# Prefix norms ahead of the scans, a second value buffer, and float32 sums of squares on GpSimd for two ffn and two final norms

**Profiler page.** One profiled execution on the slowest core, in us unless ns is written; L12 is line 12 of the kernel. 1 busy time (PEld: TensorE's weight loads), 2 busy tenths in 40 slices (PEclk: granted clock), 3 DMA queues, 4 the chain that ended last, 5 costly groups with the idle time before them and its releaser, 6 DMA issues.

```text
span 1035.8 us, 17515 instructions; the slowest of 8 cores (1029.8 to 1035.8 us)
## 1 busy us (share of the span) xinstructions
PE 948.0 (92%) x4746; PEld 454.6 (44%) x4837; DVE 450.7 (44%) x720; ACT 393.3 (38%) x752; POOL 458.9 (44%) x462
## 2 busy tenths in 40 slices
PE   4788787888999988899999999999999999999995
PEld 1244543453454544444444444444444444444453
DVE  3668529434757758555553133222211111111446
ACT  2557334346355563745653112111111111111343
POOL 1636149156365964678812544232333333332210
PEclk9899899999999988899999999999999999999998
DMA  8999830281320032034009610009002200000224
GB/s 206 256 207 204 137 59 1 100 208 30 95 71 1 19 146 42 1 91 73 1 2 156 94 36 1 1 9 155 1 1 43 40 1 1 1 1 1 82 83 163
DMA packets 17318, 72.94 MB, mean 70 GB/s; under 512 B 2640, under 2 KB 4816, under 8 KB 13136
## 3 DMA queue, kind: packets, MB, share of 16 engines
q0 software_dynamic: 5184, 32.70, 18.9%
q1 hardware_dynamic: 12048, 39.13, 11.7%
HBM read 89.85 MB, written 14.68 MB: 101 GB/s over the span
## 4 chain that ended last, share of the span: by engine, by line
PE 75%; DVE 7%; ACT 6%; issue 5%; DMA 4%; POOL 2%; DVEq 0%; another core or an unknown queue 0%; ACTq 0%; SPq 0%; POOLq 0%
PE psum L372 29%; PE psum L761 20%; PE psum L717 4%; PE psum L621 4%; PE psum L611 3%; PE psum L387 2%; PE psum L533 2%; DMA sb_wreg<-w_out 2%; PE psum L484 2%; PE psum L361 2%; PE psum L426 1%; PE psum L813 1%; POOL sb_scr L1729 1%; DVE sb_scr L1269 1%; DMA sb_wreg<-w_in 1%
## 5 line engine op out<-in xcount | busy, mean ns | idle before, releaser
L372 PE MATMUL psum<-sb_scr,sb_wreg 128*128 128x512 bf16 x1234 | 290.8, 386 | 9.0 <-ACT sb_scr L1030 3.5
L1408 DVE TENSOR_TENSOR sb_xt<-sb_xt,psum 128x512 f32<-128x512 f32 x184 | 124.4, 686 | 321.2 <-PE psum L761 266.4
L1936 POOL TENSOR_TENSOR sb_scr<-sb_scr 128x512 bf16<-128x512 f32 x128 | 132.5, 1039 | 254.8 <-ACT sb_scr L1192 254.8
L1192 ACT ACTIVATE sb_scr<-psum 128x512 f32<-128x512 f32 x128 | 76.4, 597 | 348.6 <-PE psum L372 324.0
L372 PEld LDWEIGHTS psum<-sb_scr,sb_wreg 128*128 128x128 bf16 x1264 | 123.9, 99 | 158.7 <-issue 19.6
L761 PE MATMUL psum<-sb_scr,sb_wreg 128*128 128x512 bf16 x720 | 161.6, 379 | 1.0
L1238 DVE SCALAR_TENSOR_TENSOR sb_scr<-sb_xt,sb_gains,psum 128x512 bf16<-128x512 f32 x128 | 87.0, 741 | 70.5 <-ACT psum L852 70.5
L761 PEld LDWEIGHTS psum<-sb_scr,sb_wreg 128*128 128x128 bf16 x736 | 72.0, 98 | 87.3 <-issue 1.7
L1717 POOL TENSOR_TENSOR sb_scr<-sb_xt 128x512 bf16<-128x512 f32 (+1 forms) x72 | 77.2, 1098 | 47.0 <-PE psum L361 39.5
L387 PE MATMUL psum<-sb_wreg,sb_scr 128*128 128x512 bf16 x252 | 57.5, 379 | 4.1 <-ACT sb_scr L880 3.8
L621 PE MATMUL psum<-sb_wreg,sb_scr 128*128 128x512 bf16 x248 | 59.7, 389 | 0.9 <-issue 0.3
(11 more groups left out here) (155 smaller groups left out, 1138.4 us busy)
## 6 DMA issues: line engine op xcount, KB each, us to landing
sb_wreg<-w_ff POOLq DMA_DIRECT2D x12, 1024.0 KB, 13.6
sb_xt<-xp SPq DMA_DIRECT2D x16, 512.0 KB, 7.6
sb_xt<-x SPq DMA_DIRECT2D x16, 512.0 KB, 13.4
y<-sb_xt SPq DMA_DIRECT2D x16, 512.0 KB, 3.1
sb_scr<-w_ff POOLq DMA_DIRECT2D x4, 1024.0 KB, 20.5
sb_wreg<-w_in POOLq DMA_DIRECT2D x3, 1024.0 KB, 28.4
sb_wreg<-w_in POOLq DMA_DIRECT2D x4, 512.0 KB, 8.9
sb_wreg<-w_xk POOLq DMA_DIRECT2D x2, 1024.0 KB, 18.7
```

The source lines that it names most:

```text
L372: ins = pe.matmul(bank[b], w[:, kc, c0:c0 + 128], src[:, kc, :], start=(kc == 0), stop=(kc == 7))
L1192: a.activation(out=rtmp[i % 3], in_=bank[b], func=AF.Relu).then_inc(s_relu, 1)
L1408: v.tensor_tensor(x[:, dc, :], x[:, dc, :], bank[b], ALU.add).then_inc(s_res, 1)
L1936: p.tensor_tensor(uT[c % 2][:, fc, :], r, r, ALU.mult).then_inc(s_u, 1)
```

**Starting point.**

| what | value |
|---|---|
| time, median of 3 runs | 1040.38 us (1038.97 to 1041.43) |
| the profiled execution's own time | 1037.37 us |
| its span, slowest core | 1035.8 us |
| PE busy | 948.0 us (92%) |
| DVE, ACT, POOL busy | 450.7, 393.3, 458.9 us |
| chain that ended last, share of PE | 75% |
| POOL, float32 multiply 128x512 (L1729) | 1039 ns mean |
| POOL, float32 add 128x512 (L1729) | 1267 ns mean |

**Reference program.**

```python
def rmsnorm(x, g):
    xf = x.astype(jnp.float32)
    y = xf * lax.rsqrt(jnp.mean(xf * xf, axis=-1, keepdims=True) + EPS)
    return (y * g.astype(jnp.float32)).astype(x.dtype)
...
    # S_t = diag(f_t) S_(t-1) + k_t v_t^T, o_t = S_t^T q_t
    h = rmsnorm(x, norm_mix_g[l])
    q_pre, f_pre, i_pre, g_pre, p = jnp.split(jnp.einsum('bsd,de->bse', h, w_in[l]), split_at, axis=-1)
    f = lb + (1.0 - lb) * jax.nn.sigmoid(f_pre); log_f = jnp.log(f); k = 1.0 - f
    o = hgrn2_chunkwise(silu(q_pre), k, i_pre, log_f)
    o_a = rms(o) * hgrn_norm_g * silu(g_pre)
    o_b = multiscale_pool(p, w_pool[l], pool_scale[l])
    x = x + concat(o_a, o_b) @ w_out
    hq = rmsnorm(x, norm_x_g[l]); hm = rmsnorm(mem, norm_mem_g[l])
    x = x + attention(hq, hm) @ w_xo
    hf = rmsnorm(x, norm_ffn_g[l])
    u = jnp.square(jax.nn.relu(hf @ w_ff1)); x = x + u @ w_ff2
return rmsnorm(x, final_norm_g)
```

**Change tried.** The prefix changes its order: the norm of P1 comes before the scans of P0 on VectorE, and half of P1's squares move from ScalarE to VectorE. On ScalarE the rsqrt of a prefix norm moves (after the tanh of the tile, and after a copy of kdT), and copies of v and kdT change places with logarithms and exponentials. vtok and kdT get a second buffer for the prefix, and the first tile's second pair of logarithms one of its own. The norm of M goes ahead of a scan, and the last prefix states are placed among the value products of the memory. The norms F2, F3, Z0 and Z1 join SUMMED: GpSimd forms their sums in float32 before the first squares of u (F2), or behind the squares of u of a step (F3, Z0, Z1), and one matmul each is left.

```diff
 NI = {n: i for i, n in enumerate(NORMS)}
-SUMMED = ("X1", "X2", "X3", "F0", "F1")
+SUMMED = ("X1", "X2", "X3", "F0", "F1", "F2", "F3", "Z0", "Z1")
 SQ4 = ("m2", "m3", "X0")
...
         kdp = [kd, view(40, 2048, BF16, "p (h t) -> p h t", h=2)]
+        kdTp = [kdT, view(42, 2048, BF16, "p (h n k) -> p h n k", h=2, n=4)]
+        vtokp = [vtok, view(44, 4096, BF16, "p (n c) -> p n c", n=4)]
         def unit(off):
...
         def lb_of(i, p):
-            return Lb0 if i == 0 and p else Lb
+            return Lb0 if i in (-4, 0) and p else Lb
+
+        def kdT_of(T, p):
+            return kdTp[p] if T < 4 else kdT
+
+        def vtok_of(T):
+            return vtokp[T % 2] if T < 4 else vtok
         def spread(ap, n, w):
...
                 if kc == 0 and nb_before(n):
...
                 if n[0] == "Z":
-                    pe.wait_ge(s_sqz, 8 * int(n[1]) + kc + 1)
+                    pe.wait_ge(s_sqz, kc + 1)
                 elif n == "P0":
...
                 elif n == "P1" and kc % 2:
-                    pe.wait_ge(s_sq0a, 4 + kc // 2 + 1)
+                    pe.wait_ge(s_sq0d, 4 + kc // 2 + 1)
                 else:
...
             def sums_one(n):
-                need_hT(nb_before(n))
+                if nb_before(n):
+                    need_hT(nb_before(n))
                 pe.wait_ge(s_sq, sq_n(n, 7))
...
                 for hh in range(2):
...
                     for n in range(4):
-                        ins = pe.matmul(bank[b][:, 128 * hh:128 * hh + 128], kdT[:, hh, n, :],
-                                        vtok[:, n, 128 * h:128 * h + 128], start=(n == 0), stop=(n == 3))
+                        ins = pe.matmul(bank[b][:, 128 * hh:128 * hh + 128], kdT_of(T, p)[:, hh, n, :],
+                                        vtok_of(T)[:, n, 128 * h:128 * h + 128], start=(n == 0), stop=(n == 3))
                 ins.then_inc(full[b], 1)
...
             need_hT("M")
-            def kv_proj(nm, w, place0):
-                for jp in range(4):
+            def kv_proj(nm, w, place0, jps=range(4)):
+                for jp in jps:
                     if jp % 2 == 0:
...
             kd_T(3, 0, "P")
-            kv_proj("xv", xv_w, 2)
+            kv_proj("xv", xv_w, 2, (0, 1))
+            prefix_states(3, 0)
             kd_T(3, 1, "P")
-            prefix_states(3, 0)
+            kv_proj("xv", xv_w, 2, (2, 3))
             prefix_states(3, 1)
...
                 src = hT[m % 2]
-                bb = [take(("p", m, g), "G", (s_pb, 4 * m + g + 1)) for g in range(3)]
+                ring_of = "G" if m else "P"
+                bb = [take(("p", m, g), ring_of, (s_pb, 4 * m + g + 1)) for g in range(3)]
                 for kc in range(8):
...
                         if kc == 7:
                             ins.then_inc(full[bb[g]], 1)
-                proj(("p", m, 3), "G", (s_pb, 4 * m + 4), w, 384, src)
+                proj(("p", m, 3), ring_of, (s_pb, 4 * m + 4), w, 384, src)
             def scores(m, h, name):
...
                 if c < 15:
                     for fc in range(8):
                         ff1(c + 1, fc, "F")
-                        if c < 2:
-                            sums(f"F{c + 2}", fc)
+                        if c < 2 and fc == 4 * c + 1:
+                            sums_one(f"F{c + 2}")
                 if c < 15:
                     for dc in range(8):
                         ff2(c, dc)
-                        if c > 12 and dc < 4:
-                            sums(f"Z{c - 13}", 2 * dc)
-                            sums(f"Z{c - 13}", 2 * dc + 1)
+                        if c > 12 and dc == 1:
+                            sums_one(f"Z{c - 13}")
             def ff2_half(half, d2):
...
             def sums_half(half, d2):
                 if d2 == 0:
                     need_hT(("Z1", "Z2")[half])
-                pe.wait_ge(s_sqz, 24 + 4 * half + d2 + 1)
+                pe.wait_ge(s_sqz, 8 + 4 * half + d2 + 1)
                 for j in range(2):
...
                 for h in (2 * p, 2 * p + 1):
...
                     if T < 4:
-                        if 4 * T + h >= 2:
+                        if T:
                             a.wait_ge(s_scan, 4 * T + h - 1)
...
             def copy_v(T, n):
                 b = wait_full(("v", T, n))
-                if T and T <= 4:
-                    wait_full(("pf", T - 1, 1))
+                if T == 1:
+                    a.wait_ge(s_scan, 4)
+                elif T and T <= 4:
+                    wait_full(("pf", T - 2, 1))
                 elif T:
                     wait_full(("ob", T - 5, 3))
-                a.copy(vtok[:, n, :], bank[b]).then_inc(s_va, 1)
+                a.copy(vtok_of(T)[:, n, :], bank[b]).then_inc(s_va, 1)
             def kdT_copy(T, p):
                 b = wait_full(("kdT", T, p))
-                if 2 * T + p > 0:
+                if T > 4 or (T == 4 and p):
                     pT, pp = (T, 0) if p else (T - 1, 1)
-                    wait_full(("pf", pT, pp) if pT < 4 else ("st", pT - 4, 2 * pp + 1))
-                a.copy(kdT.rearrange("p h n k -> p (h n k)"), bank_bf[b]).then_inc(s_kdT, 1)
+                    wait_full(("st", pT - 4, 2 * pp + 1))
+                elif T:
+                    wait_full(("pf", T - 1, p))
+                a.copy(kdT_of(T, p).rearrange("p h n k -> p (h n k)"), bank_bf[b]).then_inc(s_kdT, 1)
             a.wait_ge(s_set, 1)
...
             for h in range(4):
                 tanh_f(0, h)
+            rs("P1")
             ln_f(0, 0)
-            for kc in range(1, 8, 2):
-                a.wait_ge(x_in[1][kc // 2], 16)
-                a.activation(out=sq_at("P1", kc), in_=xt[:, 1, kc, :], func=AF.Square).then_inc(s_sq0a, 1)
             ln_f(0, 1)
-            rs("P1")
-            exps_prefix(0, 0)
-            exps_prefix(0, 1)
             for T in range(1, 4):
                 for h in range(4):
...
                 if T == 1:
+                    exps_prefix(0, 0)
+                    exps_prefix(0, 1)
                     copy_v(0, 0)
                     copy_v(0, 2)
-                if T < 3:
-                    rs(f"P{T + 1}")
+                kdT_copy(T - 1, 0)
+                rs(f"P{T + 1}" if T < 3 else "M")
                 ln_f(T, 0)
-                kdT_copy(T - 1, 0)
+                copy_v(T, 0)
                 kdT_copy(T - 1, 1)
                 ln_f(T, 1)
-                copy_v(T, 0)
                 copy_v(T, 2)
-                if T == 3:
-                    rs("M")
                 exps_prefix(T, 0)
...
             for jp in (0, 2):
+                if jp == 2:
+                    kdT_copy(3, 1)
                 b = wait_full(("xv", jp))
                 a.copy(flat(vT, jp), bank[b]).then_inc(s_kva, 1)
-            kdT_copy(3, 1)
             def copy_stage():
...
                 if c < 2:
                     rs(f"F{c + 2}")
+                if c == 15:
+                    final_squares(2)
                 if c > 12:
-                    final_squares(c - 13)
                     rs(f"Z{c - 13}")
...
             def copy_v(T, n):
                 b = wait_full(("v", T, n))
-                if T and T <= 4:
-                    wait_full(("pf", T - 1, 1))
+                if T == 1:
+                    v.wait_ge(s_scan, 4)
+                elif T and T <= 4:
+                    wait_full(("pf", T - 2, 1))
                 elif T:
                     wait_full(("ob", T - 5, 3))
-                v.tensor_copy(vtok[:, n, :], bank[b]).then_inc(s_vd, 1)
+                v.tensor_copy(vtok_of(T)[:, n, :], bank[b]).then_inc(s_vd, 1)
             for i in range(2):
...
             v.tensor_scalar(small[:, 12:16], small[:, 0:4], -0.25, 0.75, ALU.mult, ALU.add).then_inc(s_sm, 1)
+            for kc in range(1, 8, 2):
+                v.wait_ge(x_in[1][kc // 2], 16)
+                v.tensor_tensor(sq_at("P1", kc), xt[:, 1, kc, :], xt[:, 1, kc, :], ALU.mult).then_inc(s_sq0d, 1)
             v.wait_ge(s_set, 3)
...
                 for h in (2 * p, 2 * p + 1):
                     v.wait_ge(s_ln, 4 * T + h + 1)
-                    v.tensor_tensor_scan(out=Dp[h], data0=ones512, data1=Lb[:, h % 2, :], initial=0.0, op0=ALU.mult,
+                    v.tensor_tensor_scan(out=Dp[h], data0=ones512, data1=lb_of(T - 4, p)[:, h % 2, :], initial=0.0, op0=ALU.mult,
                                          op1=ALU.add).then_inc(s_scan, 1)
...
                 ins.then_inc(s_ext, 1)
-            def steps(q):
-                for h in range(4):
+            def steps(q, hs=range(4)):
+                for h in hs:
                     b = wait_full(("pf", q, h // 2))
...
                 norm(f"P{T}", xt[:, T % 3], hT[T % 2], kcs)
+            norm_prefix(1)
             scans_prefix(0, 0)
             scans_prefix(0, 1)
-            norm_prefix(1)
             kd_prefix(0, 0)
...
             scans_prefix(3, 0)
+            norm("M", memT, hm)
             copy_v(3, 1)
...
             steps(2)
-            norm("M", memT, hm)
```

(19 more changed lines are left out.)

**Effect.** The kernel now needs 1.3% less time.

| kernel | time, median us | ratio to the kernel before (95% interval) |
|---|---|---|
| before | 1039.89 | |
| changed | 1025.84 | 0.9872 (0.9840 to 0.9904) |

A forecast was written before the change was run, and what follows sets the result against it. TensorE, busy 92% of the span with 75% of the chain of waits, was taken as the bound. 1040.4 - 7 (matmuls) - 10 (prefix) = 1023.4; predicted 1023.5 us, range 1016.5 to 1031.

The forecast's parts named there:

- prefix term: In the prefix, earlier norm of P1 and moved states together take off 10 us, an estimate between 6 and 14.
- 28 matmuls against ones: In the ffn and at the end, four norms each lose seven of eight matmuls; with a 1.70 us wait, about -7 us.
- GpSimd's longer work hides: GpSimd's added multiplies and adds, 17 us a norm around squares of u, hide behind six psum banks and three relu buffers.
- A wait of 8 us at each norm: Strongest way to a slower kernel: float32 sums block squares of u at four norms, giving 1055 us; slower 0.03.
- The first wait: In the prefix, the norm of P1 moves ahead of the scans to near 31.5 us, cutting TensorE's wait by 5.6 us.
- Part given back in tiles 2 and 3: Part of the 5.6 us is lost in tiles 2 and 3, where ScalarE copies before forming the norm.
- Regained at the norm of M: The part lost in tiles 2 and 3 returns at M, whose norm stood last on VectorE; TensorE waited 5.00 us.
- The last prefix states among the memory's value products: States put between the value products remove about 3 us more before 136.38 us.
- The weights land well before use: In the prefix the DMA engines are full, but the weights were expected to arrive well before use.

**Why the prediction held, with a prefix term too large.**

The change made the kernel 13.3 us faster (ratio 0.9872), against 17 us forecast. Two separate causes make it. The four float32 sums on GpSimd alone, put into the kernel before, gave 6.4 us (4.0 to 9.0, ratio 0.9938), as TensorE lost 28 matmuls. The new order of the prefix alone gave 4.4 us (2.3 to 6.3, ratio 0.9958).

- **28 matmuls against ones, 7 us forecast.** Right, 6.4 us alone. The stage from the first ff2 product to the half tiles fell from 406.9 to 401.2 us, both with the old prefix and with the new one.
- **GpSimd's longer work hides.** Nearly so. The sums of F3, Z0 and Z1 delay squares of u, but TensorE did not wait for those. The sum of F2 ahead of the first squares of u did cost something: a relu on ScalarE waited 9.91 us for GpSimd, ScalarE's norm of F1 stands behind the relus, VectorE's norm and residuals behind that, and an output product of the attention waited 1.51 us for a residual. That is nearly the 1.70 us that TensorE had waited for GpSimd's squares of F2 before and that the forecast counted as gained. A wait of 8 us at each norm, named as the way to a slower kernel, did not occur.
- **The first wait, 5.6 us.** The wait for the norm of P1 was the right place, the size was not. The f products of P1 began 4.1 us earlier instead of 5.6. The norm was to start near 31.5 us and started at 34.49. The half of P1's squares that moved to VectorE ran into GpSimd's half, and its last two took 5.09 us instead of 2 x 0.69. That delayed the sums by 1.2 us at most, as GpSimd's own half ended only at 30.07 and VectorE's at 31.24. ScalarE then loaded a function table for 1.28 us ahead of the norm's two activations. The estimate had no term for it: before, such a load ended at 30.10, ahead of the logarithms, and none stood at the norm. With the norm of P1 put behind the scans again, the f products of P1 start 6.6 us later and the kernel takes 5.1 us more (0.9921), so most of a delay at this place reaches the end.
- **Part given back in tiles 2 and 3.** The direction was right, the size not: from P1's f products to the end of the prefix tiles 9.3 us were lost, +5.2 against -4.1. With GpSimd's squares of P2 and P3 cut to 8 of 512 columns and the norm ahead of the copy of kdT, the kernel is 21.7 us faster than before, 8.4 us more than the change itself, and the stretch from P1's f products to the end of the prefix tiles is 69.0 us again (68.1 before, 77.1 changed, medians of the cores' own stretches). Either edit alone changed no time clear of noise (0.9869 and 0.9872), but took 2.1 and 3.2 us off this stretch. So the two causes are that squares of GpSimd stretch VectorE's scans, a pair from 2.33 to as much as 3.91 us, and that the copy stands ahead of the norm on ScalarE, 1.6 us in tile 2 (23.9 to 22.3 us for it) and 2.3 us in tile 3. A long single wait of TensorE, 5.33 us, adds a lower granted clock (0.59) for the products behind it; with both edits that wait is 2.07 us and the clock stays at 1.00.
- **Regained at the norm of M.** This step failed. The wait of 5.00 us is gone, but the norm itself started hardly earlier, at 109.1 us in the median of the cores, before at 110.2, since all ahead of it was later. TensorE came to the end of the prefix tiles 5.2 us late, as much as it once waited: the memory's keys began at 113.9 us, before at 113.8.
- **The last prefix states among the memory's value products, 3 us.** Right in size, but only in part for this reason: from the first key product to the first p projection it takes 19.6 us, before 22.5. Of these 2.9 us, 1.3 come at the first two groups of key products, which hold no states (5.2 us, before 6.5). There the granted clock was 0.50 to 0.56 in all cores behind the wait of 5.00 us, and 1.00 in five of eight after.
- **The weights land well before use.** True of the prefix itself, but not one stage further on. Some cores wait for w_out, 3.4 us in one core of the changed kernel, and up to 4.7 us in the other kernels with the new prefix, whether their first p projection begins at 126.0 us or at 137.5. The transfer itself took longer there, up to 22.2 us against at most 17.6 with the old prefix; why is open. It is not shown either that this is what hid the gain of the two edits singly: their 2.2 and 2.7 us at the first p projection are near the 2.1 us between the changed kernel and the new prefix alone, which run the same instructions up to there.
- **Sum.** The prefix term of 10 us was the one mis-sized: it measured 4.4 us alone, below the 6 to 14 given for it. The first p projection, where it was to be seen, came 3.0 us earlier. With both obstacles away it came 10.7 us earlier (126.0 against 136.7). So the forecast left out what the engines do to each other; that 10.7 is near 10 does not confirm its price, as that kernel also leaves out most of GpSimd's squares of two tiles. That the whole came as close as it did is partly luck, as the forecast had named nothing of the next gain.

Between the first p projection and the folding of the attention's weights another 2.9 us appear. Two waits of TensorE for ScalarE, 0.45 us behind the first p projection and 0.94 us ahead of the second, are gone in all cores. First the two rows of the kernel before (core 2), then those of the changed kernel (core 6):

```profile
143.39 8.79 PE L372 MATMUL psum<-sb_scr,sb_wreg 128*128 128x512 bf16 x39 [0.45 <-ACT sb_scr L979]
...
185.36 5.34 PE L533 MATMUL psum<-sb_scr,sb_wreg 128*128 128x512 bf16 x24 [0.94 <-ACT sb_scr L1036]
```

```profile
140.19 8.80 PE L381 MATMUL psum<-sb_scr,sb_wreg 128*128 128x512 bf16 x40
...
180.41 5.34 PE L544 MATMUL psum<-sb_scr,sb_wreg 128*128 128x512 bf16 x24
```

The diff gives the first p projection its psum banks from another ring (`ring_of`), of six banks instead of three, which fits both; no run tried it alone. Another part goes with the granted clock from 135 to 150 us, 0.89 in three of eight cores before and 1.00 in all after. Later stages lasted one of two lengths some 1.5 us apart from core to core (from the attention's first output product to ff2 135.3 or 136.7 us in the changed kernel). What picks between them is open.

**What to carry to other kernels.**

Before work is moved to be earlier on one engine, look at what the other engines do in that stretch: a scan of VectorE with two inputs from SBUF, 1.2 us long alone, took up to 2.0 us in the changed kernel with GpSimd's squares beside it. Follow a gain stage by stage over all cores, as a wait that disappears in one place (5.00 us here) can be spent in another, with the next stage beginning where it did. If two single repairs change nothing, try both together before either is dropped, and know first by how much two executions of the same instructions differ (2.1 us at the first p projection here).

**What the hardware showed that I had not expected.**

VectorE's operations differ in what GpSimd does to them. In the kernel before, GpSimd's squares of P2 ran beside a norm and then the decayed keys. First the timeline of POOL, then that of DVE:

```profile
38.01 9.36 POOL L1717 TENSOR_TENSOR sb_scr<-sb_xt 128x512 bf16<-128x512 f32 x8 [7.20 <-DMA sb_xt<-xp]
```

```profile
37.10 5.36 DVE L1238 SCALAR_TENSOR_TENSOR sb_scr<-sb_xt,sb_gains,psum 128x512 bf16<-128x512 f32 x8
42.37 5.55 DVE L1292 SCALAR_TENSOR_TENSOR sb_scr<-sb_scr 128x512 bf16<-128x512 f32 x4
...
72.17 2.49 DVE L1292 SCALAR_TENSOR_TENSOR sb_scr<-sb_scr 128x512 bf16<-128x512 f32 x4
```

The norm, with one tensor from SBUF and one from PSUM, took 0.67 us a piece, as it does in the changed kernel with GpSimd idle (5.35 us for eight at 34.49). The decayed keys, with two tensors from SBUF, took 5.55 us instead of 2.49. So it was the norm that could run beside the squares unharmed, and the new order put the scans there. The Trainium skill's page "SBUF — State Buffer", section "Who interferes with whom", says that an operation of VectorE with two SBUF inputs contends with one of GpSimd that reads SBUF. By the same section the pair of ports they share is an exclusive lock. The trace agrees: of VectorE's two squares begun at 26.15, the first took 4.49 us and ended at 30.63, 0.56 us after GpSimd's four squares end at 30.07 (26.04 + 4.03); the second took its usual 0.68. So the first was held through four instructions of GpSimd, not one. Scans beside squares fared otherwise: where they overlap fully in the changed kernel, a scan took 1.99 to 2.00 us and a square 1.95 to 1.96.
